# A decoder layer: order of the norm, the logits and the sums of h inside the heads, and the place of the conv tails

**Profiler page.** The page is one execution under the profiler, slowest core; times in us unless marked ns, Lnnn a source line. Parts: engine busy times, 40 slices in busy tenths (PEclk is TensorE's granted clock), DMA queues, the critical chain, the costliest instruction groups (busy, mean ns, idle before and its releaser), DMA issues.

```text
span 2622.7 us, 44423 instructions
## 1 busy us (share of the span) xinstructions
PE 2512.1 (96%) x18544; PEld 2467.8 (94%) x18544; DVE 1820.0 (69%) x2580; ACT 1096.7 (42%) x1594; POOL 183.6 (7%) x290
## 2 busy tenths in 40 slices
PE   8998998999989999999999999999998998999995
PEld 7998988989979999999999999999998998999995
DVE  5457658487578787877788778876668778775222
ACT  5343444354453434434443344444445335334332
POOL 1001001011010000000000011100000000011000
PEclk8999999999999999999999999999999999999997
DMA  6214324234253344334434445554447557557221
GB/s 190 81 50 153 99 79 155 84 117 135 78 173 104 97 112 111 99 82 113 113 97 113 113 123 164 166 152 119 119 119 250 146 164 236 151 160 222 80 80 72
DMA packets 438010, 332.56 MB, mean 127 GB/s; under 512 B 12388, under 2 KB 413200, under 8 KB 434864
## 3 DMA queue, kind: packets, MB, share of 16 engines
q1 hardware_dynamic: 410192, 226.97, 31.4%
q0 software_dynamic: 27632, 102.93, 11.8%
HBM read 268.80 MB, written 61.06 MB: 126 GB/s over the span
## 4 chain that ended last, share of the span: by engine, by line
PE 82%; DVE 10%; ACT 3%; DMA 3%; issue 2%; POOL 0%; ACTq 0%; SPq 0%; DVEq 0%; POOLq 0%
PE bank L1433 32%; PE acc L1433 24%; PE acc L1368 13%; PE acc L403 6%; PE acc L1273 2%; DVE w_lo L379 1%; DMA raw<-in_w_out 1%; PE acc L1336 1%; ACT w_hi L375 1%; DVE s_lo L1677 1%; PE bank L1301 1%; DVE states L1660 1%; DMA x_rows<-in_x_prompt 1%; PE bank L1333 1%; DVE kd_seq L1682 1%
## 5 line engine op out<-in xcount | busy, mean ns | idle before, releaser
L1552 DVE TENSOR_TENSOR ring_lo<-pa,ring_hi 128x1024 fp32r<-128x1024 f32 x476 | 581.7, 1222 | 212.7 <-ACT ring_hi L838 206.9
L838 ACT ACTIVATE ring_hi<-pa 128x1024 fp32r<-128x1024 f32 x476 | 502.5, 1056 | 366.2 <-PE bank L1433 226.0
L1368 PE MATMUL acc<-act_y,w_hi 128*128 128x288 f32 x2560 | 530.5, 303 | 27.1 <-DVE o_c L1737 18.5
L1433 PE MATMUL bank<-act_x,ring_hi 128*128 128x288 f32 x2240 | 452.9, 296 | 11.2 <-DVE act_x L2114 8.7
L1368 PEld LDWEIGHTS acc<-act_y,w_hi 128*128 128x128 f32 x2560 | 421.5, 194 | 32.3 <-issue 31.5
L1433 PE MATMUL bank<-act_y,ring_hi 128*128 128x288 f32 x2112 | 428.4, 297 | 7.6 <-DVE act_y L2114 6.6
L1433 PE MATMUL acc<-act_x,ring_hi 128*128 128x288 f32 x1984 | 396.4, 294 | 0.0
L1368 PE MATMUL acc<-act_y,w_lo 128*128 128x288 f32 x1280 | 383.7, 300 | 0.0
L1433 PEld LDWEIGHTS bank<-act_x,ring_hi 128*128 128x128 f32 x2240 | 365.4, 191 | 12.3 <-DVE act_x L2114 9.6
L1433 PEld LDWEIGHTS bank<-act_y,ring_hi 128*128 128x128 f32 x2112 | 343.6, 191 | 8.6 <-DVE act_y L2114 7.0
L1433 PE MATMUL bank<-act_x,ring_lo 128*128 128x288 f32 x1120 | 334.2, 298 | 0.0
(11 more groups left out here) (307 smaller groups left out, 3179.4 us busy)
## 6 DMA issues: line engine op xcount, KB each, us to landing
pa<-in_w_in SPq DMA_DIRECT2D x208, 512.0 KB, 5.2
raw<-in_w_in SPq DMA_DIRECT2D x40, 1024.0 KB, 5.6
states<-in_state_gla POOLq DMA_DIRECT2D x32, 512.0 KB, 4.1
out<-states POOLq DMA_DIRECT2D x32, 512.0 KB, 3.2
pa<-in_w_branch_a SPq DMA_DIRECT2D x32, 512.0 KB, 5.0
pa<-in_w_branch_b SPq DMA_DIRECT2D x32, 512.0 KB, 4.6
raw<-in_w_out SPq DMA_DIRECT2D x16, 1024.0 KB, 6.0
gate_tile<-gate_d POOLq DMA_DIRECT2D x32, 288.0 KB, 3.3
```

Source lines behind the costliest of these rows:

```text
L838: A(ring_hi[g % RING][:, :], piece_of[src][u % 2][:, :], ACT.Copy).then_inc(part_hi, 1)
L1368: mm = nc.tensor.matmul(half_bank[h % 2][:, 0:HALF], (w_hi, w_lo)[a][par][:, k * P:(k + 1) * P], y_of(k, b, j), start=(k == 0 and n == 0), ...
L1433: mm = nc.tensor.matmul(out, (ring_hi, ring_lo)[a][r][:, k * P:(k + 1) * P], slot_of(slot, b)[:, k, :], start=(p in (0, 1, 3) and k == 0 a ...
L1552: V.tensor_tensor(ring_lo[g % RING][:, :], piece_of[SOURCE[p]][u % 2][:, :], ring_hi[g % RING][:, :].bitcast(F32), ALU.subtract).then_inc( ...
```

**Timings so far.**

- time, median of 3 runs: 2628.43 us (2628.36 to 2631.74)
- profiled execution: 2624.45 us, span 2622.7 us, granted clock 0.98
- TensorE matmuls (PE): 2512.1 us busy, 96%
- DVE: 1820.0 us, 69%
- ACT: 1096.7 us, 42%
- chain that ended last: PE 82%, DVE 10%, ACT 3%, DMA 3%, issue 2%

**Task.**

```
h = rmsnorm(x, norm_g)
ga, gb, cB, cC, cx, cg, q, k, v, gg, lr = split(h @ w_in)
u = cC * cx                                  # short conv; its last 2 rows ("tails") are an output
za = cB * causal_conv3(u, state_conv) * silu(cg)
a_logit = lr @ w_alpha2 + b_alpha            # GLA, 4 heads
log_a = log_sigmoid(a_logit) / 16
o, S = gla_chunked(q * DK**-0.5, k, v, log_a, state)   # prompt in chunks; one state per sample
zb = rmsnorm(o, gla_norm_g) * silu(gg)
x = x + (sigmoid(ga) * (za @ w_a) + sigmoid(gb) * (zb @ w_b)) @ w_out
y = rmsnorm(x, final_norm_g)
```

**Change tried.** In the heads ACT's softplus is cut in two: `abs_logits` (the reading of the logits) goes right behind `save_half`, and `root` goes behind it, ahead of the chunk's outputs. On DVE `log_decays` is cut likewise: `neg_logits` goes ahead of the sample and chunk updates, and `normalise` right behind these. The sums of `h` are made one operation at a time and in other halves. The transposes of the tails and ACT's copy of them go to the next pair and the next product.

```diff
 # ACT, heads
+                i = head_at(h, AT_LOGITS + 1)
+                if i is not None:
+                    abs_logits(i)
+                i, c = bit_at(h - 1, AT_MEAN)
+                if i is not None:
+                    root(h, i, c)
                 i, c = bit_at(h - 1, AT_CHUNK[:NT])
                 if i is not None:
                     chunk_outputs(i, c)
...
-                i, c = bit_at(h - 1, AT_MEAN)
-                if i is not None:
-                    root(h, i, c)
                 if h == NH - 2:
                     split_hi(0)
-                if h - NH in (-8, -5, -2, -1):
-                    q = {-8: 0, -5: 1, -2: 2, -1: 3}[h - NH]
+                if h - NH in (-6, -5, -2, -1):
+                    q = {-6: 0, -5: 1, -2: 2, -1: 3}[h - NH]
 # ACT, pairs
-                    if kind == "g" and p == 0 and FIRST[u][1] in (3, 7):
+                    if kind == "g" and p == 1 and FIRST[u][1] in (3, 7):
                         save_tails(FIRST[u][1] // 4)
 # TensorE, pairs
-                    if p == 0 and u < U_X and u % 16 == 14:
+                    if p == 0 and u < U_X and u % 16 == 15:
                         turn_tails(u // 16)
 # DVE, heads
                     level_diff(i, l)
+                i = head_at(h, AT_LOGITS + 1)
+                if i is not None:
+                    neg_logits(i)
                 ij = bit_at(h - 1, AT_SEQ)
                 if ij[0] is not None:
                     sample_update(*ij)
                 ic = bit_at(h - 1, AT_CHUNK[:NT])
                 if ic[0] is not None:
                     chunk_update(*ic)
+                ic = bit_at(h - 1, AT_MEAN)
+                if ic[0] is not None:
+                    normalise(h, *ic)
...
                     subtract_lo(dve, h // 2 + 2, h // 2 % 2)
-                ic = bit_at(h - 1, AT_MEAN)
-                if ic[0] is not None:
-                    normalise(h, *ic)
-
-                if h == NH - 9:
-                    h_diff(0, (0, 0), (0, 1))
+
+                if h - NH in (-9, -8, -7):
+                    h_diff(0, (0, 0), (0, 1), h - NH + 9)
                 if h == NH - 6:
                     dve.wait_ge(seq_mm, NS * H)
                     dve.wait_ge(sp_out, 16 * H)
-                    h_neg(1, 0, (1, 1))
+                    h_neg(1, 0, (1, 1), 0)
+                    h_neg(1, 0, (1, 1), 1)
+                if h == NH - 5:
                     dve.wait_ge(x_hi, 1)
                     x_low(0)
-                if h == NH - 3:
+                if h == NH - 4:
                     for r in range(2):
                         dve.wait_ge(st_out[r], 16 * (NS // 2) * H)
                     dve.wait_ge(o_ready, NCH * H)
-                    h_diff(2, (1, 1), (0, 1))
+                    h_diff(2, (1, 1), (0, 1), 0)
+                    h_diff(2, (1, 1), (0, 1), 1)
+                if h == NH - 3:
+                    h_diff(2, (1, 1), (0, 1), 2)
+                    dve.wait_ge(o_out[0], 16 * 3 * H)
+                    dve.wait_ge(o_out[1], 16 * 2 * H)
+                    h_neg(3, 1, (1, 0), 0)
                 if h == NH - 2:
                     split_lo(0)
                     add_pieces(1)
                     add_pieces(2)
-                    dve.wait_ge(o_out[0], 16 * 3 * H)
-                    dve.wait_ge(o_out[1], 16 * 2 * H)
-                    h_neg(3, 1, (1, 0))
                     dve.wait_ge(x_hi, 2)
                     x_low(1)
+                    h_neg(3, 1, (1, 0), 1)
```

More of the change, by code:

```diff
@@ L945, in level_exp, with abs_logits @@
                 ins.then_inc(lvl_exp, 1)
-            def softplus(i):
+            def abs_logits(i):
                 act.wait_ge(logits, i + 1)
@@ L954, in softplus @@
                 ins.then_inc(abs_done, 1)
+            def softplus(i):
                 act.wait_ge(abs_done, i + 1)
@@ L1576, in h_of, with h_diff, h_neg @@
                 return act_y[:, kh * KH:(kh + 1) * KH, b, j * HALF:(j + 1) * HALF].bitcast(F32)
-            def h_diff(q, a, b):
+            def h_diff(q, a, b, step):
                 low, high = x_f32[:, q, 0, :, :], x_f32[:, q, 1, :, :]
[L1581 to L1586, removed]
-                low = x_f32[:, q, 0, :, :]
[L1589 to L1592, removed]
+                if step == 0:
+                    link(V.tensor_tensor(low, h_of(*a, 1), h_of(*b, 1), ALU.subtract))
+                if step == 1:
+                    link(V.tensor_tensor(high, h_of(*a, 0), h_of(*b, 0), ALU.subtract))
+                if step == 2:
+                    link(V.tensor_tensor(low, low, high, ALU.add))
+                    dve.sem_inc(x_raw, 1)
+            def h_neg(q, t, b, step):
+                low = x_f32[:, q, 0, :, :]
+                if step == 0:
+                    link(V.scalar_tensor_tensor(out=low, in0=x_f32[:, t, 0, :, :], scalar=-1.0, in1=h_of(*b, 0),
+                                                op0=ALU.mult, op1=ALU.subtract))
+                if step == 1:
+                    link(V.tensor_tensor(low, low, h_of(*b, 1), ALU.subtract))
+                    dve.sem_inc(x_raw, 1)
             def x_low(q):
@@ L1738, in normalise, with neg_logits @@
                 ins.then_inc(o_ready, 1)
-            def log_decays(i):
+            def neg_logits(i):
                 dve.wait_ge(abs_done, i + 1)
@@ L1747, in log_decays @@
                 ins.then_inc(neg_part, 1)
+            def log_decays(i):
                 dve.wait_ge(neg_part, i + 1)
```

**Effect.** The kernel now needs 1.0% less time.

The changed kernel takes 2602.34 us, the median of 5 runs (2600.87 to 2604.38), against 2628.43 us of before (5 runs, 2618.79 to 2637.13). The ratio is 0.990, with a 95% interval of 0.9882 to 0.9917: faster by 1.0%, or 26 us. The two executions that were profiled are 23.6 us apart.

A forecast was written before the change was run, and what follows sets the result against it. TensorE, busy 96% of the span, was taken to set the time: 2628 us less 39 at stake, plus 13 returning as waits, less 1 for single steps, gives 2601; with room for an overlooked wait, 2603 us, range 2592 to 2615.

The forecast's parts named there:

- TensorE bounds the kernel and the change only moves waits: Whole span: TensorE is busy 96% of it, and the change adds and drops no work there.
- The stakes: Heads and tails: 18.5 us of norm waits, 5.4 logits, 5.8 tails; with slow stretches of 7 and 2.5, 39 us.
- About 13 us of it come back as waits for kd_seq: Short halves of each head: norm ahead of the sample split moves the wait to kd_seq, 4 us a head, 12 to 14.
- two or three short halves: In each head, the halves where no chunk fills TensorE; there the wait moves to kd_seq, 4 us a head.
- The slow stretches behind long waits: TensorE runs slower for a while after long waits: 7 us together in heads 0 to 2, 2.5 us after tail waits.
- the three slow halves of before: Halves of heads 0 to 2 after norm waits: 9.34, 8.63 and 8.07 us where 6.33 to 6.40 is usual.
- The norm's place is the worst of it: Heads: halves wait for DVE's late norm, 18.5 us; the worst norm ends at 251.51, in front near 242.
- The single steps of the sums of h bring 1 us: Spreading the 2.56 us operations of h over more halves gains 1 us, as the pairs' start still waits for transfers.
- Nearly all of the 110 us of idle time lies in or beside the heads: Location claimed for nearly all of TensorE's 110 us of idle time.
- The strongest way to be slower: Heads: root and norm ahead of state rounding delay each of 32 samples about 1 us net; 2640 us; slower 0.02.

**Why the prediction was right in the time, and wrong in its terms.**

The forecast was 2603 us (2592 to 2615) and the measured time is 2602.3. The main cause of the gain is this: TensorE, which is busy 96% of the span, waits 16.7 us less (44.6 us before, 27.9 after, in the heads and at the tails), and its clock is granted a little more. In the two profiled executions, 23.6 us apart, its idle time fell by 18.2 us and its busy time, for the same matmuls, by 5.4 us, at a clock of 0.982 against 0.980. Over the runs the clock's median is 0.982, against 0.978 over eighteen further runs of before: by an estimate some 10 us of a span of 2600 (0.004 of it; by the same rule the profiled pair would give 5.2 us, and 5.4 were measured). The waits are read from the traces; the clock's part was not isolated.

By parts of the change: with norm, logits and sums of `h` put back in the heads and only the tails moved, the kernel took 2624.3 us, 21.9 us more than with all parts. With the tails alone put back it took 2609.5 us, 7.1 us more. The three parts in the heads overlap, and put back one at a time they cost 1.6, 3.0 and -2.6 us. The kernels ran on more than one chip, and a difference of a few us is not clear of noise.

Point by point:

- *TensorE bounds the kernel and the change only moves waits.* Right. DVE's busy time is 1818.7 us against 1820.0, and the matmuls are as many.
- *The stakes are 18.5 us of waits for the norm, 5.4 for the logits and 5.8 for the tails.* Too small. Four more gaps, 8.6 us, stood in the profile under "issue", without a named engine, and were late norms too: with the norm put back alone they returned together with the 18.3 us of named ones. This term was left out of the sum.
- *About 13 us of it come back as waits for kd_seq*, the decayed keys that DVE makes for a sample. The mechanism was right, the size was not: kd_seq went from 6.3 to 27.9 us, 21.6 us more. That is 7 us more in each of the first three heads (0.2 us before, 6.9 to 7.5 after) and not 4; the last head had 5.8 us before and has 6.3 after. The prediction charged the norm's chain to two or three short halves and did not count how much other work DVE has there, with 4 or 5 samples of a head waiting: after the change it works from 241 to 252 us with 1.7 us of pause, and the sample of that half waits 3.02 us. With 1.2 us of DVE work taken out of each chunk's norm the kd_seq waits fell to 19.8 us and the kernel to 2591.6 us, so a good part of this wait is DVE's work and not the order of it.
- The two errors cancel, 8.6 against 8.6: the prediction's waits net to 18.5 + 5.4 + 5.8 - 13 = 16.7 us, the measured ones to 16.7. That the time was hit so closely is luck in these two terms.
- *The slow stretches behind long waits give 7 us in the heads and 2.5 at the tails.* At the tails it came: TensorE is busy there without a gap, at the full clock. In the heads it was too large for the profiled pair, whose busy time fell by 5.4 us in all, which leaves about 3 us there. By the clocks of all runs both together are some 10 us against the 9.5 forecast, but the runs do not show where. The prediction took the three slow halves of before as bound to the waits they followed. One more, of 8.38 us, stood among four of before, and slow halves of 8.23 and 8.04 us remain after. With the norm late but logits and sums moved the clock is just as high (0.983). The Trainium skill, "TensorE: Matmul & The Clock Gate", Part 1, says that TensorE's clock has two levels, 1.2 and 2.4 GHz, and that the number of slow matmuls at a kernel's start differs between runs of one kernel. Over the whole span the runs here differ too: eighteen of before had granted clocks of 0.976 to 0.981 and took 2621.0 to 2635.5 us, the fastest at 0.981.
- *The norm's place is the worst of it* (so the weight of the sum). Not shown by the runs: the norm put back alone costs 1.6 us. But none of the three parts in the heads can be priced alone, since they overlap. By the medians the norm's place is worth 1.6 us with the other parts moved, 12.4 us with the sums of h in blocks and 13.3 us with the logits late. The logits' place is worth 3.0 us with the norm in front and 14.7 us with it late. Only the tails stand apart: 7.1 us from above and 7.7 us from below, against 8.3 us that the prediction counted.
- *The single steps of the sums of h bring 1 us.* Put back alone they made the kernel 2599.8 us, 2.6 us faster and not clear of noise; with the norm late they are worth 8.2 us by the medians and 3.4 by the ratios to before. A sample of the last head waits behind three operations of 2.56 us either way, 3.4 us with the norm in front and 4.1 with it late. But the heads' waits are as long as in the changed kernel in the first case (27.0 us against 27.9) and 5.7 us longer in the second (34.8 against 29.1).
- *Nearly all of the 110 us of idle time lies in or beside the heads.* Misread: of TensorE's idle time before, 45 us lie between 169 and 853 us, 12 in the first 44 us, 6 in the pairs up to 1985 us, 17 from there to 2390 us and about 28 behind the last product. The sum does not use it.
- *The strongest way to be slower, 2640 us, by late samples.* Half of it happened: the samples are late. They take no more than the halves gave: with the norm alone put back the waits sum to 29.1 us, against 27.9. DVE does the same work either way, and TensorE waits for it at one point or the other.

What stays open is the clock. With norm and logits both late its median was 0.979, against 0.983 with the norm alone late, an estimated 10 us where the waits differ by 4.5 us; but one of those four runs had 0.983 and took 2611.9 us.

The Trainium skill, "Perfetto Trace Analysis", section "Optimization Strategy", advises to find the gaps of the engine that matters and the semaphore behind each. The waits of 18.5 us for the norm are such gaps; the norm's return alone (18.3 + 8.6 + 2.2 us of waits against 27.9) shows that the semaphore that comes last may only be the first that a busy engine sets late.

**What to carry to other kernels.**

Before a wait is booked as a gain, count the work of the engine that it waits for up to the next point where it is waited for; if that engine has no pause there, a new order renames the wait, and only less work shortens it. Parts of a change that each move one of several waits behind the same busy engine can be worth little one by one (here -3 to 3 us) and some 20 us together, so price them from both sides, put back alone and made alone. Gaps that a profile puts down to "issue" at a place where others wait for a semaphore belong to the same account.

**What the runs showed of the hardware.**

Kernels with like sums of small gaps can be granted different clocks: with 34 and 33 us of waits in the heads (norm and logits late; logits late alone) the medians were 2618.6 and 2605.3 us, at granted clocks of 0.979 and 0.984. The first had 0.983 in one of its four runs, the one whose waits were read. Before's eleven runs on one chip spread over 14 us, from 2621.0 us at 0.981 to 2635.5 at 0.978, and the five of the changed kernel over 3.5 us at 0.980 to 0.982. The kernels with a median clock of 0.982 or more spread over 2 to 8 us, those with less over 9 to 16 us.

Moving the root of the norm ahead also spared ACT table loads of 1.28 us: before 14 of them stood in front of the root, after 11, and three fewer stood in front of an exponential (6 and 3). ACT had 1594 instructions before, 1588 after, and 1594 again with the norm alone put back. ACT is 42% busy, and the runs show no gain in time from it.
